# Scores of the odd mixer: two single-pass products of a split query with split keys instead of padded fp32 products

**Profiler page.** The page is one execution under the profiler, slowest core; times in us unless marked ns, Lnnn a source line. Parts: engine busy times, 40 slices in busy tenths (PEclk is TensorE's granted clock), DMA queues, the critical chain, the costliest instruction groups (busy, mean ns, idle before and its releaser), DMA issues.

```text
span 3289.1 us, 50845 instructions
## 1 busy us (share of the span) xinstructions
PE 3198.2 (97%) x20490; PEld 2944.4 (90%) x20490; DVE 2228.3 (68%) x3768; ACT 1232.1 (37%) x2091; POOL 86.3 (3%) x189
## 2 busy tenths in 40 slices
PE   8999999998999999989999999999999999999999
PEld 7999999977899999989999999878888878888877
DVE  4979896466577777777777777675333666566754
ACT  4111112356553343354433343564222432334432
POOL 0000000001100000010000001000000000000100
PEclk9999999999999999999999999999999999999999
DMA  5545554210122222231222222112333321122232
GB/s 222 186 170 189 180 173 132 78 33 27 41 88 68 84 78 103 84 85 66 77 84 90 103 65 96 52 49 91 97 96 101 124 77 36 60 84 73 72 104 96
DMA packets 95289, 313.85 MB, mean 95 GB/s; under 512 B 11424, under 2 KB 15712, under 8 KB 93520
## 3 DMA queue, kind: packets, MB, share of 16 engines
q1 hardware_dynamic: 88128, 290.04, 26.2%
q0 software_dynamic: 6928, 20.55, 2.2%
HBM read 300.06 MB, written 4.19 MB: 93 GB/s over the span
## 4 chain that ended last, share of the span: by engine, by line
PE 49%; DVE 4%; ACT 2%; issue 1%; DVEq 0%; ACTq 0%
PE psum L688 33%; PE psum L1166 9%; DVE rawl L667 1%; PE psum L2850 1%; PE psum L1904 1%; DVE h L772 1%; PE psum L1887 1%; ACT wh L657 0%; PE psum L2873 0%; PE psum L1785 0%; PE psum L1727 0%; PE psum L2859 0%; PE psum L3779 0%; PE psum L3297 0%; PE psum L1895 0%
## 5 line engine op out<-in xcount | busy, mean ns | idle before, releaser
L688 PE MATMUL psum<-zh,wh 128*128 128x512 f32 (+4 forms) x2352 | 757.0, 368 | 14.3 <-DVE ev L750 4.7
L657 ACT ACTIVATE wh<-raw 128x512 fp32r<-128x512 f32 (+3 forms) x551 | 447.2, 818 | 854.2 <-PE psum L688 484.9
L688 PE MATMUL psum<-zh,rawl 128*128 128x512 f32 (+4 forms) x2352 | 735.9, 359 | 0.0
L688 PE MATMUL psum<-zl,wh 128*128 128x512 f32 (+4 forms) x2340 | 732.3, 358 | 0.0
L667 DVE TENSOR_TENSOR rawl<-raw,wh 128x512 fp32r<-128x512 f32 (+3 forms) x551 | 502.5, 927 | 236.2 <-ACT wh L657 234.7
L688 PEld LDWEIGHTS psum<-zh,wh 128*128 128x128 f32 x2352 | 430.8, 190 | 66.3 <-issue 23.9
L1166 PE MATMUL psum<-formq,wh 128*128 128x386 f32 x1848 | 478.6, 340 | 11.6 <-DVE formq L969 3.5
L688 PEld LDWEIGHTS psum<-zh,rawl 128*128 128x128 f32 x2352 | 433.4, 190 | 41.0
L688 PEld LDWEIGHTS psum<-zl,wh 128*128 128x128 f32 x2340 | 431.4, 189 | 39.9 <-issue 2.9
L1166 PEld LDWEIGHTS psum<-formq,wh 128*128 128x128 f32 x1848 | 337.1, 189 | 16.7 <-DVE rawl L667 4.9
L772 DVE SCALAR_TENSOR_TENSOR h<-psum,mod,h 128x512 f32<-128x512 f32 (+1 forms) x288 | 169.8, 627 | 189.3 <-PE psum L688 189.2
(11 more groups left out here) (499 smaller groups left out, 4568.6 us busy)
## 6 DMA issues: line engine op xcount, KB each, us to landing
raw<-in_wup SPq DMA_DIRECT2D x176, 512.0 KB, 4.1
modw<-in_mod_w SPq DMA_DIRECT2D x128, 512.0 KB, 3.5
raw<-in_w_sw SPq DMA_DIRECT2D x36, 512.0 KB, 3.4
raw<-in_wdn SPq DMA_DIRECT2D x64, 256.0 KB, 3.9
raw<-in_wdn SPq DMA_DIRECT2D x32, 448.0 KB, 3.3
adaw<-in_ada_w SPq DMA_DIRECT2D x8, 1024.0 KB, 16.1
raw<-in_wdn SPq DMA_DIRECT2D x16, 512.0 KB, 3.9
raw<-in_od_in SPq DMA_DIRECT2D x16, 512.0 KB, 3.5
```

What stands on the lines that cost most here:

```text
L657: nc.scalar.activation(hi_of(n, i), x, ACT.Copy).then_inc(w_hi, 1)
L688: last = nc.tensor.matmul(psum[:, at + to:at + to + e - s], w[:, q * P:(q + 1) * P], x[:, q, s:e], start=(q == 0 and j == 0), stop=(q == s ...
```

**Starting point.**

| | us |
|---|---|
| times of three runs | 3288.86, 3288.87, 3291.91 |
| median | 3288.87 |
| span of the profiled execution | 3289.1 |
| PE busy, weight loads on PE busy | 3198.2, 2944.4 |
| DVE busy, ACT busy, POOL busy | 2228.3, 1232.1, 86.3 |

**Task.**

```python
q = rms_norm(q.reshape(b, s, D_HEADS, HEAD_DIM), q_gain)
k = rms_norm(k.reshape(b, s, D_HEADS, HEAD_DIM), k_gain)
...
s_loc = jnp.einsum('bmqhd,brmkhd->bhmqrk', qr, kblk).astype(jnp.float32) * scale + bias[None].astype(jnp.float32)
s_loc = jnp.where(col_valid[None, None, :, :, None, :], s_loc, NEG)
s_ctx = jnp.einsum('bmqhd,bchd->bmqhc', qr, k_ctx).astype(jnp.float32) * scale
p = jax.nn.softmax(jnp.concatenate([s_loc.reshape(b, nh, nqb, NA_COLS, nloc), s_ctx], axis=-1), axis=-1).astype(v.dtype)
o = (jnp.einsum('bhmqrk,brmkhd->bmqhd', p[..., :nloc].reshape(s_loc.shape), vblk)
     + jnp.einsum('bhmqc,bchd->bmqhd', p[..., nloc:], v_ctx))
```

**Modification.** The product now contracts over 128 partitions that hold one head twice. In `split_keys` a head's own 64 partitions hold the rounded upper part of its keys and the other 64 the lower part (keys minus upper part). `query_hi` holds the upper part of the query in both halves, `ox_lo` the lower part in both. Two single-pass products, upper query with split keys and lower query with split keys, add up to the whole score. For the fourth query tile of a head the two outer groups of 128 keys are taken as one operand of 256 columns. The zeros are gone. ACT makes the upper parts (`keys_hi`, `upper_query`), DVE the lower keys (`keys_lo`), POOL copies the upper query across and makes the lower query (`split_query`). The places in the queues are fixed by turn number.

```diff
+        ox_lo = sb("ox_lo", R_AT, [8, TX], f32r)
+        split_keys = sb("split_keys", FM_AT, [2, T], f32r)
+        query_hi = [sb("query_hi0", FM_AT + words(2, T), [TX], f32r),
+                    [sb("query_hi1", FM_AT + words(2, T) + words(TX), [TX], f32r),
+                     sb("query_hi2", ZQ_AT, [TX], f32r)]]
...
         def odd_pool(pool):
...
-            for m in range(4):
-                nc.gpsimd.memset(ox[0:64, m, :], 0.0)
-                pool.wait_ge(o_sq, m + 1)
-                nc.gpsimd.tensor_copy(ox[64:128, m, :], ox[64:128, 4 + m, :]).then_inc(q_padded, 1)
-                pool.wait_ge(q_padded, 2 * m + 1)
-                nc.gpsimd.memset(ox[64:128, 4 + m, :], 0.0).then_inc(q_padded, 1)
+            def split_query(m, odd):
+                own, beside = own_rows(odd), own_rows(1 - odd)
+                q, hi, lo = ox[own, 4 + m, :], query_upper(m, odd), query_lo(m, odd)
+                pool.wait_ge(q_split, query_made(m, odd, 1))
+                nc.gpsimd.tensor_copy(hi[beside], hi[own])
+                nc.gpsimd.tensor_tensor(lo[beside], q, hi[own], ALU.subtract).then_inc(q_split, 1)
...
+                    nc.gpsimd.tensor_tensor(lo[own], q, hi[own], ALU.subtract).then_inc(q_split, 1)
+            split_query(0, 1)
+            split_query(0, 0)
             for hd in range(2, 8):
+                split_query(hd // 2, 1 - hd % 2)
                 pool.wait_ge(at_s, OU0 + 4 * (hd - 1))
                 pool.dma_start(nbias[:, hd % 2, :], t["nbias"][hd]).then_inc(nb_in[hd % 2], 16)
...
+        def upper_query(act, m, odd):
...
+            nc.scalar.activation(query_upper(m, odd)[own], ox[own, 4 + m, :], ACT.Copy).then_inc(q_split, 1)
...
+        def keys_hi(act, m, odd):
+            act.wait_ge(o_kn, 2 * m + 2)
+            if m:
+                act.wait_ge(at_qk, OU0 + 8 * m - 4 + 4 * odd)
+            if m or odd:
+                act.wait_ge(k_split, keys_made(m, odd, 1) - 1)
+            own = own_rows(odd)
+            nc.scalar.activation(split_keys[own, odd, :], okv[own, m, :], ACT.Copy).then_inc(k_split, 1)
+        def keys_lo(dve, m, odd):
+            dve.wait_ge(k_split, keys_made(m, odd, 1))
+            own, beside = own_rows(odd), own_rows(1 - odd)
+            nc.vector.tensor_tensor(split_keys[beside, odd, :], okv[own, m, :], split_keys[own, odd, :],
+                                    ALU.subtract).then_inc(k_split, 1)
...
             def score(i):
                 u = OUNITS[i]
                 if i % 4 == 0:
-                    pe.wait_ge(q_padded, 2 * u.m + 2)
-                    pe.wait_ge(o_kn, 2 * u.m + 2)
+                    odd = u.hd % 2
+                    pe.wait_ge(q_split, query_made(u.m, odd, 3))
+                    pe.wait_ge(k_split, keys_made(u.m, odd, 2))
...
-                for k, c, w in u.keys:
-                    last = nc.tensor.matmul(u.scores()[:, c:c + w], u.query, k, start=True, stop=True)
+                for k, c in u.keys:
+                    for part, q in enumerate(u.query):
+                        last = nc.tensor.matmul(u.scores()[:, c:c + 256], q, k, start=part == 0, stop=part == 1)
                 last.then_inc(at_qk, 1)
...
             def later(n, k):
...
+                upper_query(act, 0, 1 - k)
                 q_square(act, 2 + k)
...
                 if turn == 4:
+                    keys_hi(act, 0, 0)
                     v_copy(act, 0, 0)
                 beside_splits(act, run, count, hi_beside)
             v_copy(act, 0, 1)
+            keys_hi(act, 0, 1)
             for i in range(NO + 3):
+                if i % 8 == 7 and i < NO - 1:
+                    keys_hi(act, i // 8 + 1, 0)
                 if i < NO:
...
                 beside_splits(act, run, od_chunks(i), hi_beside)
+                if i % 8 == 2 and i < NO - 8:
+                    upper_query(act, i // 8 + 1, 1)
+                if i % 8 == 5 and i < NO - 8:
+                    upper_query(act, i // 8 + 1, 0)
+                if i % 8 == 1 and 8 < i < NO:
+                    keys_hi(act, i // 8, 1)
...
+                if turn == 4:
+                    keys_lo(dve, 0, 0)
                 beside_splits(dve, run, count, lo_beside)
...
                     scale_scores(OUNITS[i])
+                if i % 8 == 7 and i < NO - 1:
+                    keys_lo(dve, i // 8 + 1, 0)
                 if 1 <= i <= NO:
                     divide(OUNITS[i - 1])
+                if i % 8 == 1 and i < NO:
+                    keys_lo(dve, i // 8, 1)
                 if i in OD_DRAIN:
                     drain_kv(OD_DRAIN[i])
```

More of the change, by code:

```diff
@@ L301, in build @@
         od_s = sb("od_s", SCR_AT, [3, 512])
+        ox_lo = sb("ox_lo", R_AT, [8, TX], f32r)
[3 more added lines that the diff above has]
+                     sb("query_hi2", ZQ_AT, [TX], f32r)]]
+        assert words(2, T) + words(2, TX) <= words(5, UNIT) and TX <= 4 * P
         UROW = TX + 64
@@ L2546, in build @@
         nb_in = [S("nb_or_swa_loaded0"), S("nb_or_swa_loaded1")]
-        q_padded = S("odd_query_padded")
+        q_split, k_split = S("odd_query_split"), S("odd_keys_split")
         pool_in, pool_mm, pool_cp = S("pooled"), S("pool_sum"), S("pool_copied")
@@ L2568, in build, with own_rows, query_upper, query_lo @@
         OD_CHUNKS = [2] * 18 + [1] * 6
+        def own_rows(odd):
+            return slice(64 * odd, 64 * odd + 64)
+        def query_upper(m, odd):
+            return (query_hi[1][m % 2] if odd else query_hi[0])[:]
+        def query_lo(m, odd):
+            return ox_lo[:, m if odd else 4 + m, :]
+        def query_made(m, odd, step):
+            return 6 * m + (0 if odd else 3) + step
+        def keys_made(m, odd, step):
+            return 4 * m + 2 * odd + step
         class OddUnit:
@@ L2579, in __init__ @@
                 self.r = slice(self.hd % 2 * 64, self.hd % 2 * 64 + 64)
-                k = okv[:, self.m, :]
+                k = split_keys[:, self.hd % 2, :]
                 if self.n < 3:
                     at, self.bias = self.n * P, nbias[:, self.hd % 2, 0:512]
-                    self.keys = [(k[:, at:at + 256], 0, 256), (k[:, TX:T], 256, 256)]
+                    self.keys = [(k[:, at:at + 256], 0), (k[:, TX:T], 256)]
                     tiles = (self.n, self.n + 1, 4, 5)
@@ L2586, in __init__ @@
                     self.bias = nbias[:, self.hd % 2, 256:768]
-                    self.keys = [(k[:, TX:T], 0, 256), (k[:, 0:P], 256, P), (k[:, 3 * P:TX], 256 + P, P)]
+                    ends = k[:, 0:TX].rearrange("p (a k) -> p a k", a=4)[:, 0:4:3, :]
+                    self.keys = [(k[:, TX:T], 0), (ends, 256)]
                     tiles = (4, 5, 0, 3)
@@ L2591, in __init__ @@
                 self.half = slice(64 * (i % 2), 64 * (i % 2) + 64)
-                self.query = query_tile(ox[:, self.m if self.hd % 2 else 4 + self.m, :], self.n)
+                self.query = (query_tile(query_upper(self.m, self.hd % 2), self.n),
+                              query_tile(query_lo(self.m, self.hd % 2), self.n))
                 if self.n < 3:
@@ L2658, in odd_pool @@
                 pool.dma_start(nbias[:, hd % 2, :], t["nbias"][hd]).then_inc(nb_in[hd % 2], 16)
-            pool.wait_ge(pool_mm, 4)
-            for m in range(4):
-                nc.gpsimd.memset(ox[0:64, m, :], 0.0)
-                pool.wait_ge(o_sq, m + 1)
-                nc.gpsimd.tensor_copy(ox[64:128, m, :], ox[64:128, 4 + m, :]).then_inc(q_padded, 1)
-                pool.wait_ge(q_padded, 2 * m + 1)
-                nc.gpsimd.memset(ox[64:128, 4 + m, :], 0.0).then_inc(q_padded, 1)
+            low, high = own_rows(0), own_rows(1)
+            def split_query(m, odd):
[4 more added lines that the diff above has]
+                nc.gpsimd.tensor_tensor(lo[beside], q, hi[own], ALU.subtract).then_inc(q_split, 1)
+                if odd:
+                    nc.gpsimd.tensor_tensor(lo[own], q, hi[own], ALU.subtract).then_inc(q_split, 1)
+                else:
+                    pool.wait_ge(q_split, query_made(m, 0, 2))
+                    nc.gpsimd.tensor_tensor(lo[own], q, hi[own], ALU.subtract).then_inc(q_split, 1)
+            split_query(0, 1)
+            split_query(0, 0)
             for hd in range(2, 8):
+                split_query(hd // 2, 1 - hd % 2)
                 pool.wait_ge(at_s, OU0 + 4 * (hd - 1))
@@ L2682, in pool_copy @@
                                  scale=cols[:, CS + g:CS + g + 1]).then_inc(pool_cp, 1)
+        def upper_query(act, m, odd):
+            if m:
+                act.wait_ge(at_qk, OU0 + (8 * m - 8 if odd else 8 * m - 4))
+            else:
+                act.wait_ge(drained, DR[OX.n[4]])
+            if m or not odd:
+                act.wait_ge(q_split, query_made(m, odd, 1) - 1)
+            act.wait_ge(pool_mm, m + 1)
+            own = own_rows(odd)
+            nc.scalar.activation(query_upper(m, odd)[own], ox[own, 4 + m, :], ACT.Copy).then_inc(q_split, 1)
         def q_square(act, m):
```

**After the run.** The kernel needs nearly the same time, 0.26% more.

The changed kernel takes 3299.03 us (median of seven runs, 3297.17 to 3301.62) against 3288.87 before (seven runs, 3287.91 to 3293.34). The medians are 10.2 us apart; all runs taken together give the ratio 1.0026, 95% interval 1.0017 to 1.0035, which is 8.6 us (5.6 to 11.5). The profiled spans differ by 7.9. In every execution whose time and span are both known, the span is 1.8 to 2.5 us less than the time, so the profiled execution of the kernel before, whose span of 3289.1 lies 0.2 over the median, took 2 to 3 us more than the median. The changed kernel is slower, by a little more than the 0.2% that can be told here; the forecast was +4.6, within 0.2%, and the time lies at the upper edge of the range (3299).

What follows compares the result with a forecast made beforehand. PE was busy for 97% of the span, but the attention stage's chain changes hands among PE, DVE and ACT. Its terms summed to +4.2 us, with POOL's +0.5 to +4.7; forecast 3293.5, range 3287 to 3299.

Steps and rivals of the forecast that it cites:

- case 1: Whole stage: two waits on DVE and the idle clock eat what PE saves; 3293.5, own range 3289 to 3296, chance 0.70.
- From unit 9 to 11: DVE chain: wait for ACT's key copy plus subtraction +2.95, less 0.15 for the score and 0.1 slack: +2.7 us.
- From 17 to 19: DVE's wait for the key copy and its subtraction again, +2.95, less 0.15 for the score: +2.8 us.
- Units 23 to 26: DVE chain: subtraction +0.88, score 24 −0.3, the subtraction at unit 25 taken at +0.4: +1.0 us.
- The +0.6 for an upper query on ACT: Units 19 to 23: the chain runs through ACT and one upper query lies in it, +0.6 us.
- Case 5: Score products do not run as single passes; 4.2 us of saving falls away: +8.9, 3298, chance 0.02.
- the clock, charged once: PE stands still before unit 11, the granted clock falls behind it: +1.7 us once, bounds 0 and twice 1.7.
- scores 3 to 8: Units 3 to 8, with PE as the chain: six shorter scores at −0.30 each, −1.8 us.
- the fall behind unit 19: A second clock fall, placed before unit 19, was taken as hidden by ACT's chain and charged nothing.
- POOL beside DVE, +0.5: Units 5 and 13: a POOL query split slows DVE's weight split, +0.25 each, +0.5 us, bounds 0 and 2.4.
- case 2: Units 5 and 13: POOL blocks DVE in full, 3.3 us each; +10.8, 3300; sign: splits over 2 us; chance 0.17.
- the score: Each unit on PE: score shortens from 0.86 to 0.56 us, saving 0.30; ceiling 9.6 us over 32 units.

Runs made afterwards that it cites:

- with the queries: Changed kernel without the key splits of heads 2 to 7, which use split keys of heads 0 and 1; query splits kept: 0.9997 of the kernel before.
- the scores alone: Changed kernel without key and query splits of heads 2 to 7, which use split operands of heads 0 and 1: 0.9983 of the kernel before.

**Why the prediction came out as it did.**

**Right.** The mechanism of case 1, and most of its terms. From unit 9 to 11 the stage falls behind by 2.79 us (DVE takes up unit 9 at 2104.90 and unit 11 at 2115.93, before at 2105.00 and 2113.24): forecast +2.7. From 17 to 19: +2.80, forecast +2.8. Units 23 to 26: +1.11, forecast +1.0. Units 0 to 3: +0.34, forecast +0.2. Units 27 to 31: −0.75, forecast −0.7. The +0.6 for an upper query on ACT between units 19 and 23 is there: 0.8 with the queries against the scores alone. The wait on DVE, the order on ACT and PE's gaps ahead of units 11 and 19 are where it put them. Case 5 is out: the products run as single passes.

**Wrong: the clock, charged once.** The sum had it at unit 11 alone, with 1.7 us. That one fall cost 0.6. But from unit 3 to 9 the stage gained nothing (+0.10) where "scores 3 to 8" stood with −1.8, and 1.2 of this is a fall behind unit 3 (1.0 is the weight split at unit 5). PE stands still ahead of it for 3.15 us, 1.63 in the kernel before, because scores 0 to 2 are shorter while DVE has the subtraction of unit 1 in addition (with that subtraction a unit later the gap is 2.06); the scores-alone kernel, which keeps that one subtraction, shows it without any of the later waits:

```profile
2076.00:2078.00 2.00, 0.03 (x1) 0.00 (x0) 2.00 (x4) 0.00 (x0) 0.00 (x0) 1.00 0.00 0
2078.00:2080.00 2.00, 0.82 (x4) 0.82 (x5) 1.62 (x5) 0.84 (x3) 0.00 (x0) 0.78 0.00 0
2080.00:2082.00 2.00, 2.00 (x8) 2.00 (x8) 1.49 (x3) 1.19 (x2) 0.00 (x0) 0.50 0.00 0
```

And the fall behind unit 19, called hidden by ACT's chain, was not: units 19 to 23 gave +1.33 for +0.15, and 1.1 of it is the clock. Three falls at 2.9 us stand for one at 1.7, inside the stated bound of twice 1.7.

**Wrong: the term "POOL beside DVE, +0.5".** At units 5 and 13 it is 1.0 each, 2.0 in the profiled execution, inside the stated bound of 2.4. It was sized by a row where a split lost 0.42 beside a 0.61 us copy, and slack of a few tenths was then set against it; a subtraction holds the split up for longer. By the forecast's own sign, splits of over 2 us (2.24 measured), this is case 2, but the blocking stays under the 2.4 us from which that case was to decide: it is case 2's mechanism at a third of its price. POOL's first subtraction delays the split by 1.0 us, the second one does not: it starts while the split runs, and it is POOL that loses time (2.13 for 1.29). Case 2 had charged both subtractions, and 1.84 each where the first takes 1.29. The Trainium skill, "SBUF — State Buffer", section "SBUF: two separate sides", says that of a VectorE instruction with two SBUF inputs and a GpSimd instruction that reads SBUF, whichever starts first holds the shared port and the other blocks for its whole length. The rows at unit 5 agree in both directions (2.24 for 1.24 on DVE, then 2.13 for 1.29 on POOL); by that rule the price could have been read off as the rest of POOL's instruction at the moment when DVE starts.

**Left out: ACT's queue at units 11 and 25.** An upper query stands ahead of the square of the keys at unit 11 as at unit 19, and was charged at 19 alone (0.6). With the queries it costs 0.8 at each. And from unit 26 to 27 the stage loses 0.62 where the sum had nothing: ACT's copy of the last pair's keys, behind the exponential of unit 25, is on the chain there, and with the copy ahead of that exponential units 25 to 27 take 0.9 less.

**Too small on the other side: the score.** Its own length came out as forecast, 0.56 us from its first product to the next product behind it. But from unit 4 to 5 and 12 to 13 the kernel gains 0.39 and 0.40 us, not 0.30; over the stretches where PE is the chain (4 to 5, 7 to 9, 12 to 13, 15 to 17) 2.3 for 1.8. The rest lies ahead of the score, where the forecast did not look: at unit 12 its first product starts 0.42 us behind the transposes (2119.90 to 2120.32), in the kernel before 0.50 (2115.76 to 2116.26).

Together: +1.2 for the clock, +1.5 for POOL, +1.0 for the upper queries, +0.6 from 26 to 27, −0.5 for the scores, 3.8, against the 3.8 us by which the stage (+8.46) missed the forecast (+4.7). The likeliest case was the right one; its terms were sized from one row each and looked for in fewer places than they had. Nearly all misses go the same way. Case 1 had its own range up to 3296; that the stated range still reached the time is in part luck, since its upper part was put there for cases 2 and 5, and neither came out as priced.

**What to carry to other kernels.**

When PE gets faster ahead of a wait that it doesn't set, the time goes into a longer gap, and a fall of the granted clock behind it has to be looked for at every such gap, not once: here it came at three of them, and not in every profile. A helper operation put on GpSimd was paid by a two-input subtraction of VectorE beside it: place it in a unit where VectorE has none on the chain, and read its price as what is left of it when VectorE arrives. An engine that is mostly idle, as ScalarE here, can still be the chain for one unit: a short copy in its queue then costs its full length. A slow instruction in a stretch need not be what the stretch lost by: follow what the next link of the chain waited for. A consumer set right behind its producer on another engine's queue costs the wait, its own length and the clock; one unit later in the queue, with the same instructions, 8 of the 10 us were back here.

**What the runs showed of the hardware.**

Two engines each lost time to the other around one DVE instruction at unit 5, first DVE (1.0 us), then POOL (0.84): this looks like taking turns, not like both running at a lower rate. A DVE divide with one tensor input suffers too: beside POOL at 2079.39 it took 1.10 us instead of 0.49. The drain, which reads one operand from PSUM, did not: with the query split earlier it took 1.10 us beside POOL's subtraction (2089.01), and 1.10 at unit 9 of the changed kernel, where POOL does nothing (2110.25).

```profile
2079.39 1.28 POOL L2695 TENSOR_TENSOR ox_lo<-ox,query_hi 64x512 fp32r<-64x512 f32 x1
2079.85 1.10 DVE L3154 TENSOR_SCALAR od_s<-od_s,rinv 128x512 f32<-128x512 f32 x1
```

The time of one kernel goes with the mean granted clock of its span: the kernel with the query split earlier took 3294.7 us at a mean of 0.994 and 3303.2 at 0.990. This fits a clock that falls at more or fewer places from run to run, as the two profiles of unit 3 show it; that it makes up the scatter is not shown, since a profile shows one run.
